# Projection weights laid out by chunk, first chunk in three pieces, and the samples' attention in four column groups

### What does this kernel compute?

```python
def temporal_block(x, p, attend, conv_buf, h0):
    proj = x @ p['w_in']
    q, k, v, xr, yr, ga, gb = jnp.split(proj, offs, axis=-1)
    ...
    o_attn, nk, nv = attend(q, k, v, p['attn_sinks'])
    y_rnn, new_buf, h_last = rglru_branch(xr, conv_buf, h0, ...)
    y_rnn = y_rnn * jax.nn.gelu(yr)
    merged = (jax.nn.sigmoid(ga) * (o_attn @ p['w_attn_out'])
              + jax.nn.sigmoid(gb) * (y_rnn @ p['w_rnn_out']))
    return merged @ p['w_out'], nk, nv, new_buf, h_last

def window_attention(q, k, v, q_pos, k_pos, sinks):
    ...
    m = jnp.maximum(jnp.max(logits, axis=-1, keepdims=True), sink)
    p = jnp.exp(logits - m)
    denom = jnp.sum(p, axis=-1, keepdims=True) + jnp.exp(sink - m)
    ...

def sample_attend(q, k, v, sinks, ck, cv):   # one new token of each of 8 samples, 128 keys
    keys = jnp.concatenate([ck.astype(k.dtype), k], axis=1)
    vals = jnp.concatenate([cv.astype(v.dtype), v], axis=1)
    o = window_attention(q.reshape(B, 1, T, N_KV_HEADS, GROUP, HEAD_DIM),
                         keys[:, None], vals[:, None], qpos[None], kpos[None], sinks)
    ...

# x = layer_norm(alpha * x + temporal_block(x)); x = layer_norm(alpha * x + moe(x))
# moe: router, top 4 of 32 experts, act = clamped SwiGLU(xb @ w_up[e]); y += gate * (act @ w_down[e])
```

### What was edited?

`w_in` is handed to the kernel as `w_tiled`, in which each chunk of 256 columns is one block with 8 KB in a row for each partition; before, a chunk was gathered in runs of 1 KB. The first chunk and `xT` are loaded in three pieces (feature blocks 0 to 1, 2 to 3 and 4 to 7) in place of two, and TensorE runs both tiles of the first chunk piece by piece. The identity, the small parameters, the sinks and the constants move from ScalarE's queue at the start to SyncE's queue behind the third chunk. The warm-up ahead of the first tile is eight matmuls in place of seven.

The samples' attention puts sample b at partitions 32j to 32j+31 of block i (i = b // 4, j = b % 4) in place of 16 partitions with all samples along the free axis. Scores and weighted values are matmuls that write four column groups, the probabilities are turned by two transposes of 128x128 in place of eight of 16x128, and the weighted values come out with heads on partitions, so ScalarE copies them out (`o8`) and two more transposes follow one tile later (`sample` 4). The buffers move from `sg` to `lg`, and gate 0 comes one tile later.

```diff
+FIRST = ((0, 2), (2, 4), (4, 8))
...
-    c[:NH, C_SLOPE] = [-slope(h) for h in range(NH)]
+    for h in range(NH):
+        c[h::32, C_SLOPE] = -slope(h)
...
-            chunks.append(c)
+            chunks.append(("win", c[1] // 256))
...
-              ("ga", 1): ("sample", 3), ("ga", 2): ("gate", 0), ("ga", 7): ("gate", 1), ("gb", 2): ("gate", 2)}
+              ("ga", 1): ("sample", 3), ("ga", 2): ("sample", 4), ("ga", 3): ("gate", 0), ("ga", 7): ("gate", 1), ("gb", 2): ("gate", 2)}
...
-        sgf = sg[:, :, :].rearrange("p a b -> p (a b)")
-        slog = sgf[0:NH, 1024:2048].rearrange("p (b k) -> p b k", b=DECB)
-        qz = sgf[:, 2048:2176].rearrange("p (b h) -> p b h", b=DECB)
-        pTs = sgf[:, 2176:2304].rearrange("p (b h) -> p b h", b=DECB)
+        lgf = lg[:, :, :, :].rearrange("p a b n -> p (a b n)")
+        slog = lgf[:, 0:256].rearrange("p (i k) -> p i k", i=2)
+        qz = lgf[:, 256:512].rearrange("p (b h) -> p b h", b=DECB)
+        pTs = lgf[:, 512:768].rearrange("p (b h) -> p b h", b=DECB)
+        o8 = lgf[:, 768:1024].rearrange("p (i k) -> p i k", i=2)
...
-                    w, k0 = slot(c).rearrange("p (k n) -> p k n", k=KD), 0
+                    n0 = 0
                     if c == 0:
-                        sp.dma_start(w[:, 0:4, :], win[:, 0:4, at0:at0 + 256]).then_inc(first_half, 16)
-                        k0 = 4
-                    pieces = [(w[:, k0:, :], win[:, k0:, at0:at0 + 256])]
+                        for (k0, k1), done in zip(FIRST, first_part):
+                            sp.dma_start(slot(c)[:, k0 * 256:k1 * 256], a["w_tiled"][at0, :, k0 * 256:k1 * 256])\
+                                .then_inc(done, 16)
+                        n0 = FIRST[-1][0] * 256
+                    pieces = [(slot(c)[:, n0:], a["w_tiled"][at0, :, n0:])]
...
+                if c == 2:
+                    sp.dma_start(ident, a["consts"][:, C_ID:C_ID + P]).then_inc(s_ident, 16)
+                    sp.dma_start(small_in[:, :], a["small"]).then_inc(s_par, 16)
+                    sp.dma_start(sink[:, :], a["attn_sinks"].partition_broadcast(P)).then_inc(s_misc, 16)
+                    sp.dma_start(const[:, C_ID + P:C_KEEP], a["consts"][:, C_ID + P:C_KEEP]).then_inc(s_const, 16)
+                    sp.dma_start(near[:, :], a["consts"][:, C_KEEP:C_W]).then_inc(s_const, 16)
...
-            for k in range(0, KD, 4):
-                act.dma_start(xT[:, k:k + 4, :], a["xT"][:, k:k + 4, :]).then_inc(s_xT[k // 4], 16)
-            act.dma_start(ident, a["consts"][:, C_ID:C_ID + P]).then_inc(s_ident, 16)
+            for i, (k0, k1) in enumerate(FIRST):
+                act.dma_start(xT[:, k0:k1, :], a["xT"][:, k0:k1, :]).then_inc(s_xT[i], 16)
             act.wait_ge(warm_ready, 1)
             act.activation(warm[:, :], warm[:, :], ACT.Copy)
-            act.dma_start(small_in[:, :], a["small"]).then_inc(s_par, 16)
+
             def turned_x(g, frm, col, ready, value, done):
 
                 act.wait_ge(ready, value)
@@ -632,11 +643,6 @@
                 else:
                     act.activation(xT[:, :, SEQ:T], bank[frm][:, col:col + 64].rearrange("p (d n) -> p d n", d=KD),
                                    ACT.Copy).then_inc(done, 1)
-
-            act.dma_start(sink[:, :], a["attn_sinks"].partition_broadcast(P)).then_inc(s_misc, 16)
-            act.dma_start(sinkc[:, :], a["attn_sinks"].rearrange("l h -> h l")).then_inc(s_misc, 16)
-            act.dma_start(const[:, C_ID + P:C_KEEP], a["consts"][:, C_ID + P:C_KEEP]).then_inc(s_const, 16)
-            act.dma_start(near[:, :], a["consts"][:, C_KEEP:C_W]).then_inc(s_const, 16)
...
-                    act.wait_ge(s_os, 1)
...
-                        act.activation(pTs, bank[4][:, 0:P].rearrange("p (b h) -> p b h", b=DECB), ACT.Copy)\
+                        act.activation(pTs, bank[4][:, 0:256].rearrange("p (b h) -> p b h", b=DECB), ACT.Copy)\
                             .then_inc(s_pte, 1)
+                    elif n == 3:
+                        act.wait_ge(s_pv, 1)
+                        act.activation(o8, bank[5][:, 0:256].rearrange("p (i k) -> p i k", i=2), ACT.Copy).then_inc(s_oc, 1)
 
 
             act.wait_ge(tile_evac, NT1)
...
-            stay_busy(7)
+            stay_busy(8)
...
+            for i, (k0, k1) in enumerate(FIRST):
+                pe.wait_ge(s_xT[i], 16)
+                pe.wait_ge(first_part[i] if i < len(first_part) else loaded[0], 16)
+                w = slot(0).rearrange("p (k n) -> p k n", k=KD)
+                for half in range(2):
+                    for k in range(k0, k1):
+                        last = pe.matmul(bank[half][:, 0:T], w[:, k, half * P:(half + 1) * P], xT[:, k, :],
+                                         start=k == 0, stop=k == KD - 1)
+                    if k1 == KD:
+                        last.then_inc(tile_done, 1)
+
             seen = set()
             for what, n in order:
+                if what == "tile" and n < 2:
+                    continue
...
-                            if n == 0 and k % 4 == 0:
-                                pe.wait_ge(s_xT[k // 4], 16)
-                                pe.wait_ge(first_half if k == 0 else loaded[0], 16)
...
-                            last = pe.matmul(bank[6 + b // 4][0:NH, (b % 4) * P:(b % 4 + 1) * P], qz[:, b, :],
-                                             kcT[:, b, :], start=True, stop=True)
+                            i, j = b // 4, b % 4
+                            last = pe.matmul(bank[6][32 * j:32 * j + 32, i * P:(i + 1) * P], qz[:, b, :], kcT[:, b, :],
+                                             start=True, stop=True)
                         last.then_inc(s_sc, 1)
                     elif n == 2:
                         pe.wait_ge(scores_taken, NPAIR)
                         pe.wait_ge(s_pn, 1)
-                        for b in range(DECB):
-                            last = pe.transpose(bank[4][:, b * NH:(b + 1) * NH], slog[:, b, :], ident[0:NH, 0:NH])
+                        for i in range(2):
+                            last = pe.transpose(bank[4][:, i * P:(i + 1) * P], slog[:, i, :], ident)
                         last.then_inc(s_ptt, 1)
                     elif n == 3:
                         pe.wait_ge(s_pte, 1)
                         pe.wait_ge(s_new, 16)
                         for b in range(DECB):
-                            last = pe.matmul(bank[5][:, b * NH:(b + 1) * NH], vc[:, b, :], pTs[:, b, :],
+                            i, j = b // 4, b % 4
+                            last = pe.matmul(bank[5][32 * j:32 * j + 32, i * P:(i + 1) * P], pTs[:, b, :], vc[:, b, :],
                                              start=True, stop=True)
                         last.then_inc(s_pv, 1)
+                    elif n == 4:
+                        pe.wait_ge(s_oc, 1)
+                        for i in range(2):
+                            last = pe.transpose(bank[4][:, i * P:(i + 1) * P], o8[:, i, :], ident)
+                        last.then_inc(s_ot, 1)
...
+                    dve.wait_ge(probs_turned, NPAIR)
...
-                    dist = near[0:NH, C_TDIST - C_KEEP:C_SLOPE - C_KEEP].unsqueeze(1).broadcast_to([NH, 4, P])
-                    for j in range(2):
-                        ins = dve.scalar_tensor_tensor(out=slog[:, 4 * j:4 * j + 4, :], in0=dist,
-                                                       scalar=near[0:NH, C_SLOPE - C_KEEP:C_W - C_KEEP],
-                                                       in1=bank[6 + j][0:NH, :].rearrange("p (b n) -> p b n", b=4),
-                                                       op0=ALU.mult, op1=ALU.add)
-                    link(ins)
+                    dist = near[:, C_TDIST - C_KEEP:C_SLOPE - C_KEEP].unsqueeze(1).broadcast_to([P, 2, P])
+                    link(dve.scalar_tensor_tensor(out=slog, in0=dist, scalar=near[:, C_SLOPE - C_KEEP:C_W - C_KEEP],
+                                                  in1=bank[6][:, 0:256].rearrange("p (i n) -> p i n", i=2),
+                                                  op0=ALU.mult, op1=ALU.add))
                     link(dve.tensor_reduce(srow[:, 0, :], slog, AX.X, ALU.max))
-                    link(dve.tensor_scalar(srow[:, 0, :], srow[:, 0, :], sinkc[:, 0:1], None, ALU.max))
-
-                    dve.tensor_scalar(srow[:, 1, :], srow[:, 0, :], -1.0, sinkc[:, 0:1], ALU.mult, ALU.add)
-                    dve.tensor_tensor(slog, slog, srow[:, 0, :].unsqueeze(2).broadcast_to([NH, DECB, P]),
+                    link(dve.tensor_scalar(srow[:, 0, :], srow[:, 0, :], sinkc, None, ALU.max))
+
+                    dve.tensor_scalar(srow[:, 1, :], srow[:, 0, :], -1.0, sinkc, ALU.mult, ALU.add)
+                    dve.tensor_tensor(slog, slog, srow[:, 0, :].unsqueeze(2).broadcast_to([P, 2, P]),
                                       ALU.subtract).then_inc(s_sm, 1)
                     dve.wait_ge(s_ex, 2)
                     link(dve.tensor_reduce(srow[:, 2, :], slog, AX.X, ALU.add))
```

(41 more changed lines are left out.)

### Where does the old version spend its time?

One profiled execution on the slowest core, in us unless ns is written; L12 is line 12 of the kernel. 1 busy time (PEld: TensorE's weight loads), 2 busy tenths in 40 slices (PEclk: granted clock), 3 DMA queues, 4 the chain that ended last, 5 costly groups with the idle time before them and its releaser, 6 DMA issues.

```text
span 1246.4 us, 14965 instructions
## 1 busy us (share of the span) xinstructions
PE 1209.9 (97%) x6447; PEld 587.7 (47%) x6447; DVE 377.4 (30%) x845; ACT 196.0 (16%) x420; POOL 4.6 (0%) x12
## 2 busy tenths in 40 slices
PE   8999999999999999999999999999999999999996
PEld 7888888877333333333333333333333333333332
DVE  0566256125423222232222223222222222222223
ACT  1244464000210101001111100011101110000002
POOL 0000000000000000000000000000000000000000
PEclk9999999999999999999999999999999999999998
DMA  9833455972999999999999999999999999999994
GB/s 338 248 109 103 135 203 193 315 242 87 373 375 428 429 431 432 428 432 430 429 432 430 432 430 430 428 432 430 430 429 431 429 430 431 430 431 429 432 430 170
DMA packets 75345, 451.99 MB, mean 363 GB/s; under 512 B 5760, under 2 KB 47936, under 8 KB 50680
## 3 DMA queue, kind: packets, MB, share of 16 engines
q1 hardware_dynamic: 73968, 447.84, 87.8%
q10 hardware_dynamic: 1040, 1.83, 0.4%
q0 software_dynamic: 272, 1.37, 0.3%
HBM read 449.69 MB, written 2.45 MB: 363 GB/s over the span
## 4 chain that ended last, share of the span: by engine, by line
PE 74%; DMA 23%; DVE 1%; ACT 1%; issue 0%; SPq 0%; DVEq 0%
PE pair L1123 24%; DMA slots<-in_w_up 16%; PE pair L1160 14%; PE pair L902 13%; DMA raw<-in_w_up 7%; PE pair L959 5%; PE pair L1074 3%; PE pair L1188 3%; PE pair L980 2%; PE pair L1151 1%; PE pair L1088 1%; PE pair L1111 1%; PE pair L1103 1%; DMA raw<-in_w_in 1%; PE pair L860 1%; PE pair L870 1%
## 5 line engine op out<-in xcount | busy, mean ns | idle before, releaser
L1123 PE MATMUL pair<-slots,xg 128*64 128x512 f32 x1424 | 321.8, 598 | 12.2 <-DMA slots<-in_w_up 11.6
L1123 PEld LDWEIGHTS pair<-slots,xg 128*64 128x64 f32 x1424 | 99.0, 137 | 214.7 <-issue 189.0
L1635 DVE TENSOR_TENSOR xT<-xT,pair 128x528 f32<-128x528 f32 x120 | 76.5, 698 | 395.2 <-PE pair L1188 395.2
L902 PE MATMUL pair<-xT,raw 128*128 128x264 f32 x736 | 168.8, 390 | 2.6 <-DMA raw<-in_w_in 2.6
L1160 PE MATMUL pair<-slots,at 128*64 128x512 f32 x736 | 167.9, 598 | 0.8 <-ACT at L778 0.8
L902 PEld LDWEIGHTS pair<-xT,raw 128*128 128x128 f32 x736 | 139.7, 192 | 27.5 <-issue 3.7
L1123 PE MATMUL pair<-raw,xg 128*64 128x512 f32 x624 | 141.1, 595 | 5.8 <-DMA raw<-in_w_up 5.8
L774 ACT ACTIVATE sig<-gsb 128x512 f32<-128x512 f32 x32 | 20.1, 630 | 468.6 <-DVE gsb L1645 468.6
L1160 PEld LDWEIGHTS pair<-slots,at 128*64 128x64 f32 x736 | 48.9, 136 | 92.5 <-issue 80.3
L1123 PEld LDWEIGHTS pair<-raw,xg 128*64 128x64 f32 x624 | 43.1, 137 | 94.3 <-issue 80.2
L1188 PE MATMUL pair<-gt,ysb 64*128 64x264 f32 x496 | 69.4, 409 | 0.0
(11 more groups left out here) (279 smaller groups left out, 828.6 us busy)
## 6 DMA issues: line engine op xcount, KB each, us to landing
slots<-in_w_up SPq DMA_DIRECT2D x89, 2048.0 KB, 28.9
slots<-in_w_down SPq DMA_DIRECT2D x46, 2048.0 KB, 33.3
raw<-in_w_up SPq DMA_DIRECT2D x39, 2048.0 KB, 35.0
raw<-in_w_down SPq DMA_DIRECT2D x18, 2048.0 KB, 36.8
raw<-in_w_in SPq DMA_DIRECT2D x22, 1024.0 KB, 6.1
raw<-in_w_rnn_out SPq DMA_DIRECT2D x8, 640.0 KB, 10.7
raw<-in_w_attn_out SPq DMA_DIRECT2D x4, 1024.0 KB, 5.0
raw<-in_w_out SPq DMA_DIRECT2D x4, 1024.0 KB, 4.9
```

The source lines that it names most:

```text
L902: last = pe.matmul(bank[n % 4][:, 0:T], w[:, k, half * P:(half + 1) * P], xT[:, k, :], start=k == 0, stop=k == KD - 1)
L1123: last = pe.matmul(to[h * CAP:(h + 1) * CAP, :], xg[:, 2 * (i % 2) + row, i // 2, :], w[:, c:c + 512], start=False, stop=i == UPP - 1 and ...
L1635: ins = dve.tensor_tensor(y, y, more, ALU.add)
```

### How fast was the old version?

| what | value |
|---|---|
| median of 3 runs | 1252.83 us (1252.11 to 1253.4) |
| profiled execution, its own time | 1248.2 us |
| its span | 1246.4 us |
| TensorE matmul (PE) busy | 1209.9 us, 97% |
| VectorE (DVE) busy | 377.4 us, 30% |
| ScalarE (ACT) busy | 196.0 us, 16% |
| HBM traffic | 363 GB/s over the span |
| moved from 0 to 6 us | 235 GB/s |
| moved from 6 to 9.9 us | 271 GB/s |
| eight transposes of 128x128 (L841) on PE | 1.09 us |
| recurrence's last product (L1421) ends, first use of it (L959 with yr) | 206.2 us, 236.75 us |

### Faster or slower?

About level: a run takes 0.44% less time than it did.

| | before | after |
|---|---|---|
| median of 7 runs each, one chip | 1252.83 us | 1246.15 us |
| lowest and highest run | 1251.42 to 1255.76 | 1244.01 to 1249.08 |
| ratio, 95% interval | | 0.9956 (0.9938 to 0.9973) |
| span of the profiled execution | 1246.4 us | 1244.3 us |

A forecast was written before the change was run, and what follows sets the result against it. The prediction took TensorE to bound the projection stage and transfers the expert stage, which an earlier arrival would still shift. It summed 3.7 + 2.5 = 6.2 us off 1252.8, so 1246.6 us, range 1244.2 to 1249.6.

The forecast's parts named there:

- its two terms: Start of the projection stage, about 3.7 us less, and the samples' attention on TensorE's path, about 2.5 us less.
- TensorE's path carries to the end: Projection into expert stage: transfers nearly rest before it (share 0.25, 300 to 312 us), so an earlier arrival shifts the whole stage.
- The rival: Expert stage: transfers set the end by themselves, prefetching hangs on the recurrence, time stays near 1252 us; chance of same 0.08.
- The samples' attention: On TensorE's path: 4.4 us before; two products some 0.5 us each, transposes 0.55, a switch some 0.3; removes about 2.5 us.
- Gate 0 one tile later: After the samples' attention: harms nothing, since the recurrence ended about 206 us and is needed near 236.
- The start: First chunk: 0.53 MB lands near 4.7 us, sixteen matmuls end near 12.5 instead of 16.2; removes about 3.7 us.
- The small inputs: Loads at the start: the other inputs no longer compete, so all 2.1 MB should be there by about 8 us.

### Why was the prediction right in the total, and where one of its two terms was wrong?

**The main cause.** The change is faster chiefly because the samples' attention takes 3.1 us less of TensorE's path, on which the whole kernel hangs at that point. With that part alone the stretch from the second tile to the first output projection fell from 191.75 to 188.65 us, exactly as with the whole change, and the time fell by 0.33% (0.16 to 0.50). That stretch was 191.74 or 191.75 us in all three kernels with the old samples' attention and 188.65 us in all five with the new one. The loading of the first chunk, which was to bring the larger part, brought 0.6 us in the trace of the whole change and 0.4 us in that of the start alone. The times by themselves do not rank the two: with the start alone the time fell by 0.28% (0.12 to 0.45). The traces do.

**TensorE's path carries to the end: right.** The prediction argued that the transfers of the expert stage, although busy through that stage, would not swallow an earlier arrival, because they nearly rest before it. From the first product with an expert's weights to the last product behind the experts, seven of the eight traces take 911.4 to 912.2 us, although the stage begins anywhere from 322.1 us (before) to 315.2 us (the change with the first pieces stored apart). The eighth, the change on the old weight layout, took 913.6 us, with the clock at 0.95 from 330 to 400 us. The times agree, each kernel beside before on one chip and by the median of its runs with a mean clock of 0.996 or more. With the change on the old weight layout the projection came 6.5 us earlier and the time was 7.1 us less; with the small inputs moved alone 1.5 and 1.6; with the start alone 0.4 and 1.3. With the samples' attention alone it is 3.1 and 3.7 if the 3.1 is counted from the second tile on; in its one trace, whose start was slow, the projection itself came 1.45 us earlier. That the times gain 0.1 to 0.9 us more than the marks stays open. The rival was that the transfers keep the end where it was, since prefetching hangs on the recurrence. Its premise held: the prefetch of expert weights that waits for the recurrence was issued at 206.57 us before and 206.29 after. Its conclusion did not, since the whole stage moved.

**The samples' attention, 2.5 us predicted, 3.1 measured: right mechanism, a little small.** The scores were put at 0.5 us from a product of four column groups, and took 0.65 us for 16 records in place of 1.92; the weighted values took 0.65 in place of 1.85. The Trainium skill says in TensorEngine Tiling (Array Packing), Key Properties, that different tiles of the array can run weight loads and matmuls in parallel. The trace agrees: 16 records of 128 columns in 0.65 us are 41 ns each, against 120 ns before. Counted from the start of a step to the start of what follows it, the four steps of the samples take 0.57 + 0.21 + 0.58 + 0.22 = 1.58 us, where the three before took 1.85 + 0.59 + 1.70 = 4.14. That is 2.56 us, the predicted term, by two small errors that cancel: the prediction put the old steps at 4.4 us and the new ones at about 1.9, each some 0.3 too high. The rest lies in the stretch next to it: the twenty gate tiles behind the scores took 9.01 us in place of 9.46. A trace of before has ScalarE at an exponential of 16x1024 for 1.04 us among the evacuations of those tiles, and TensorE waiting for an evacuation for 0.2 us; spread over 128 partitions the exponential is 128x256 and takes 0.41 us. That it is the cause of the whole 0.45 us is argued from this and was not run by itself. Gate 0 one tile later did no harm, as predicted: the recurrence ended at 205.9 us and was first needed at 233.0.

**The start, 3.7 us predicted, 0.6 measured: this step failed.** The prediction let the first piece land at 4.7 us and both tiles end near 12.5, by taking the rate at which bytes had moved before. In the trace after, the piece was there at 6.26 us and the tiles ended at 15.6. From 2 to 6 us only 0.89 MB moved, at 223 GB/s. The pieces of the chunk were cut out of rows of 8 KB, so the first two were read in runs of 2 KB, and the last in runs of 4 KB, whose beginnings lie 8 KB apart. With the weights in their old layout and all else of the change kept, 1.41 MB moved in the same 4 us (352 GB/s), TensorE began at 4.61 us, waited for no data and ended both tiles at 12.85 us, so that the predicted 12.5 us was nearly right for a layout that reads well. There the second tile was evacuated at 13.05 us, against 15.84 with the new layout, which therefore hid 2.8 us of the gain. The times point the same way without settling it: the ratio to before was 0.9927 (0.9902 to 0.9952) with the old layout and 0.9956 (0.9938 to 0.9973) with the new one, and the two kernels were not run side by side. What is slow is the combination: with the same 2 KB runs stored side by side, TensorE began at 5.01 us and tile two was evacuated at 12.66 us; with runs of 1 KB in rows still 8 KB apart, 4.85 and 12.88 us. The input `xT`, whose first two pieces are read in all these kernels in runs of 2112 bytes 8448 bytes apart, did not keep those two from being quick. What in the memory makes that pattern slow stays open.

The Trainium skill states, in DMA: Bandwidth & Descriptors, Latency and other measured facts, that copies between HBM tensors slow down when the rows lie a large power of two apart (207 GB/s at 512 KiB, 164 at 2 MiB, 103 at 4 MiB, 214 with the 4 MiB rows padded), and that padding the rows or laying the tile out contiguously helps. The kernel with its pieces stored apart agrees on the remedy, 328 GB/s in place of 223; the distances of that table are far larger than 8 KB, and no run here shows them.

**The small inputs: right, and worth more than all of the start together.** The prediction counted on them no longer competing. Moved behind the third chunk with nothing else changed, they let TensorE run from 6.08 us on without the wait for the second half, and the projection came 1.5 us earlier. In the whole change the new layout took back more than that, 2.8 us.

**Why the median fell by 6.7 us, the ratio by 5.5 and the path by 3.7.** The interval of the ratio, 3.4 to 7.8 us, holds 3.7. Beyond that, the granted clock is the likely reason, which is argued from the spread of the runs. The Trainium skill, TensorE: Matmul & The Clock Gate, Part 1, has the clock at either 1.2 or 2.4 GHz, and the rows here show these two, as 0.52 to 0.55 and 1.00 over stretches of 3.5 us. Among 31 runs of before, the seven with a mean clock of 0.996 or more had a median of 1248.7 us, and the nine with 0.992 or less 1254.7 us. The mean clock was 0.9937 in those 31 runs and 0.9950 in the seven after. Since the kernel after waits differently at its start, that may be an effect of the change; the runs do not separate it from chance. One part of it can be seen in the traces. The start as it was before had the second tile evacuated at 16.45 us in one trace and at 18.10 us in another, in which the clock was low from 10.8 to 14.3 us, behind the wait. The new start had it at 15.84 and, with the clock at 0.55 from 8.5 to 12.0 us, at 16.01 us. Against the slower execution of before the new start would gain 2.3 us and not 0.6. How often each case comes is not known, with one trace of a kernel. The prediction had no term for any of this, and that its total was met is in part luck: 6.2 us was forecast, and 3.7 of them were found on the path.

### What carries over to other kernels?

Price a transfer by its own pattern, run length and spacing together, and look at the first microseconds for themselves: a layout that makes whole chunks contiguous can make the pieces cut from it slow. If the first chunk is loaded in pieces, store each piece as a block of its own, and keep small loads that nobody needs yet behind it. When a kernel hangs on one engine, tell shifts by a mark on that engine early in the program (here the first output projection) and not by two profiled spans, which one lowered stretch of the clock can move by 1.6 us.

### What did the hardware show that was not expected?

- With the first weights read in runs of 2 KB whose beginnings lie 8 KB apart, all transfers together, `xT` among them, moved 0.89 MB from 2 to 6 us. With the same runs side by side they moved 1.31 MB, with runs of 1 KB in rows 8 KB apart 1.27 MB, and with runs of 1 KB from the old layout 1.41 MB.
- TensorE's clock was granted at its lower level in the middle of unbroken work (0.54 from 312.8 to 316.3 us, with 3.50 us of 3.50 busy and 107.96 of the 108.80 us before it), in one execution, and not in another at the same work (1.00, 3.50 of 3.50 us busy).
- The same start can take 1.65 us more or less from one execution to the next. In one, the first matmuls ran slowly (3.86 us) and the wait behind them covered it. In the other they took 2.02 us, TensorE waited 2.76 us, and the clock stood at 0.52 for the 3.5 us behind the wait, where nothing covered it.
